# A bidirectional state-space branch in an encoder block: its output from scanned states times powers, contracted with C on the chip, in place of output tables kept in DRAM; turns and input products in 64-column halves

## The chip, the cores and the metric

One Trainium2 chip, all 8 cores, one program on each. A core computes the whole first half of the block for all 528 tokens and the rest for its own 64 tokens; the cores exchange nothing. Time is the device time of the slowest core in microseconds.

## The reference

The input has 512 tokens of width 1024, in front of which 16 learned tokens are put (T = 528). One block is computed, and the last norm:

```
h = h + 0.5 * swiglu(rmsnorm(h))                 # 1024 -> 2816 -> 1024
h = h + mixer(rmsnorm(h))
h = h + 0.5 * swiglu(rmsnorm(h))
out = rmsnorm(h)[16:]

mixer: q, k, v, u, g_s, g_a = split(h @ w_in)
       y_attn = windowed attention(q, k, v)      # 16 heads, 4 of keys, window 128, ALiBi, sinks
       y_ssm  = z * sigmoid(z @ w_glu),  z = gelu(y + D*u)
       merged = sigmoid(g_s) * (y_ssm @ w_branch_ssm) + sigmoid(g_a) * (y_attn @ w_branch_attn)
       return merged @ w_out
```

The state-space layer has 32 groups of 16 channels (u has 512), 64 complex states in each group and direction, forward and backward. With lb = exp(lam*dt) and bb the scaled B:

```
x_t = lb * x_(t-1) + bb @ u_t          (the backward one runs from the last token)
y_t = real(C @ x_t), both directions added
```

## The kernel before

**Stages.** Feed-forward 1 for all 528 tokens, each product split in three parts of fp32r (lines 798 and 1554); projection of u, k and v for all tokens, the same way; then the core's own 64 tokens: q and the gates (`own_chunk`, 6 blocks of 512 columns, 2 chunks each), state-space layer, 8 attention tiles of two heads, GLU, branch projections, output projection, feed-forward 2, norm. Weights come in chunks of 128x2048 float32 (1 MiB) over SyncE's queue into some 18 slots (`weight_chunk`); a chunk's issue waits until the one before it in its slot has been used. Two slots (w1's and the next one's place) open when all input products are taken (`sin_mm`), five when all four outputs are (`y_mm`). Behind the attention tiles 43 chunks are streamed: 4 and 2 of the branches, 4 of the output projection, 22 up and 11 down.

**Turns.** In a stream the tokens are the stationary operand (64 columns) and the weights the moving one; the even and odd rows of K go to the two halves of the array (`half_of`), so a block leaves two 64x512 parts. `evacuate` copies them to SBUF and `turn` adds and transposes them: 4 matmuls, each with 128 columns of the copy as stationary operand and `fold` (128x64) as the moving one.

**The state-space layer** works in 4 blocks (`KS`) of 8 groups (`GB`), in chunks of 8 tokens (`CHUNK`), 66 chunks in all (`NCH`). While feed-forward 1 runs, VectorE makes three kinds of tables for each block, one every 7 chunks of weights, in the order 1, 2, 3, 0 (`MADE`): the input kernels `w1`, the output kernels `kern` (C times the powers of lb for 8 tokens), and by lags the products inside a chunk (`toep`). GpSimd writes them to DRAM (`w1_kept`, `cp_kept`, `toep_kept`); `kern` and `w1` of block 0, made last, stay in place. Later the layer goes:

- `u_tile` on VectorE puts u in place; ScalarE writes the 4 blocks to DRAM (`regroup_out`) and reads them back with 8 tokens x 16 channels on the partitions (`regroup_in`, runs of 264 bytes): block 0 by itself, then blocks 1 to 3. Each set is 8 DMAs.
- `ssm_input(i)`, TensorE: 16 matmuls of a 128-column kernel with U (66 columns), real and imaginary part. They lie between the own chunks, behind the values' chunk (`value_tile`).
- `state_inputs(i)`, ScalarE: 6 copies to `sin_`, two buffers. Behind both `regroup_in` in ScalarE's list.
- `scan(i)`, VectorE: products with phases (`cmul`), two scans along the chunks, four products that turn the used states back (`tu`), then `sx`, two buffers: for i it waits for `ssm_output(i - 2)`.
- `ssm_output(i)`, TensorE: for each half of the block's groups two matmuls of `sx` with the output kernels (`cpb`, 512 columns) and one of the own u with `toep`. One of four groups' rows is used.
- `y_out` on ScalarE picks the rows, `turn_y` on TensorE puts them in place; ScalarE copies and squares y for the GELU; VectorE does the rest of it between attention tiles.

GpSimd's list, in order: `phases_in`, `input_kernel_in(1)`, `output_kernels_in(0)`, `phases_in(1)`, `output_kernels_in(1)`, `spread_decay` twice; own part of U; `input_kernel_in(2)` and `(3)` (each waits for `sin_mm` of the one two before); phases and decays 2 and 3; `output_kernels_in(2)` and `(3)`, which read a 1 MiB table and a 0.5 MiB lag table each and wait for `y_mm` 1 and 2.

## Time and profile before

| | |
|---|---|
| time, 3 runs | 695.54, 699.01, 710.7 us; median 699.01 |
| profiled execution, its own time | 694.42 us |
| its span, core 3, the slowest | 692.7 us (all cores 684.5 to 692.7) |
| TensorE busy | 650.9 us, 94% |
| VectorE, ScalarE, GpSimd busy | 374.4, 180.9, 127.6 us |
| DMA | 125.7 MB; share of the 16 engines in slices below |

The span is that from the first to the last instruction of core 3; 1.7 us of the execution's time lie around it. TensorE's matmul ends are modelled, so a full TensorE in a row can still wait. A float32 matmul stands as two records. In rows of stretches the columns are: the stretch, its length, then busy time and number of instructions of TensorE, its weight loads, VectorE, ScalarE, GpSimd, then the granted clock (1.00 is full speed), the busy share of the 16 DMA engines and GB/s. In a timeline a bracket holds the idle time before the instruction and what ended it.

### The profile page before, as it was taken

The page shows a single profiled execution, that of the slowest core. Times are in us where ns is not written, and L with a number is a line of the kernel's source. Part 1 is how long each engine was busy: PE and PEld are TensorE (multiplying, and loading weights), DVE is VectorE, ACT ScalarE, POOL GpSimd, SP SyncE. Part 2 cuts the span into 40 slices and gives each one's busy share as a digit, 9 for nine tenths or more (in the row PEclk, how much of TensorE's full clock was granted, in tenths as well). Part 3 has the DMA queues.
Part 4 walks back from the last instruction along what each step waited for, and adds up shares of the span by engine and source line. Part 5 has one row for each costly group of instructions (what it writes and reads, how often), then busy time and mean ns, then how long its engine had stood idle before and what let it go on. Part 6 is the DMA issues. An engine that isn't in the chain of part 4 may idle for free.

```text
span 692.7 us, 11778 instructions; the slowest of 8 cores (684.5 to 692.7 us)
## 1 busy us (share of the span) xinstructions
PE 650.9 (94%) x5045; PEld 554.9 (80%) x5045; DVE 374.4 (54%) x579; ACT 180.9 (26%) x262; POOL 127.6 (18%) x279
## 2 busy tenths in 40 slices
PE   3799998999999999999999999998989887999996
PEld 3799998999999999999999999998565445444433
DVE  3754447875694757857588754442095635122111
ACT  3535213133122223142222243111322234210000
POOL 3588972000240032000200020110010000000000
PEclk9899999999999999999999999999978998999998
DMA  8633333333556636245243227898999989999990
GB/s 224 147 76 101 87 94 74 108 84 104 161 149 173 193 88 153 84 142 164 70 121 85 80 63 196 246 313 240 247 330 327 331 276 307 318 317 317 330 324 17
DMA packets 124067, 125.71 MB, mean 181 GB/s; under 512 B 16464, under 2 KB 93520, under 8 KB 122480
## 3 DMA queue, kind: packets, MB, share of 16 engines
q1 hardware_dynamic: 106944, 100.15, 50.1%
q0 software_dynamic: 6016, 22.57, 9.3%
q10 hardware_dynamic: 11056, 2.25, 2.1%
q8 instruction: 40, 0.66, 0.4%
q14 instruction: 11, 0.09, 0.1%
HBM read 112.84 MB, written 12.09 MB: 180 GB/s over the span
## 4 chain that ended last, share of the span: by engine, by line
PE 64%; issue 12%; POOL 9%; DMA 7%; DVE 3%; ACTq 3%; ACT 2%; POOLq 0%; SPq 0%; DVEq 0%
PE PS L798 48%; PE PS L810 6%; POOL prm L572 3%; DMA u_regroup<-scan_tmp 3%; ACTq L1409 2%; PE PS L1039 2%; DMA w<-w_kept 2%; DMA toep<-toep_kept 2%; PE PS L819 2%; DMA x_nat<-in_tokens 1%; PE PS L1056 1%; PE PS L864 1%; POOL prm L581 1%; PE PS L1058 1%; POOL prm L576 1%
## 5 line engine op out<-in xcount | busy, mean ns | idle before, releaser
L798 PE MATMUL PS<-xh,wh 128*128 128x264 f32 x800 | 165.8, 289 | 4.8 <-DVE ring_lo L1751 3.1
L798 PE MATMUL PS<-xl,wh 128*128 128x264 f32 x800 | 165.0, 288 | 0.0
L798 PE MATMUL PS<-xh,ring_lo 128*128 128x264 f32 x800 | 164.9, 288 | 0.0
L798 PEld LDWEIGHTS PS<-xh,wh 128*128 128x128 f32 x800 | 126.1, 191 | 6.2 <-issue 4.1
L798 PEld LDWEIGHTS PS<-xh,ring_lo 128*128 128x128 f32 x800 | 126.1, 192 | 0.0
L798 PEld LDWEIGHTS PS<-xl,wh 128*128 128x128 f32 x800 | 125.8, 191 | 0.0
L1554 DVE TENSOR_TENSOR ring_lo<-ring,wh 128x2048 fp32r<-128x2048 f32 (+1 forms) x41 | 83.6, 2038 | 37.6 <-ACT wh L1272 37.4
L1272 ACT ACTIVATE wh<-ring 128x2048 fp32r<-128x2048 f32 (+1 forms) x41 | 69.6, 1697 | 68.0 <-PE PS L798 47.3
L798 PE MATMUL PS<-gh,wh 128*128 128x264 f32 x352 | 71.8, 286 | 1.3 <-issue 1.3
L798 PE MATMUL PS<-gl,wh 128*128 128x264 f32 x352 | 71.7, 285 | 0.0
L798 PE MATMUL PS<-gh,ring_lo 128*128 128x264 f32 x352 | 71.6, 284 | 0.0
L798 PEld LDWEIGHTS PS<-gh,wh 128*128 128x128 f32 x352 | 54.4, 188 | 2.1 <-issue 2.1
L798 PEld LDWEIGHTS PS<-gh,ring_lo 128*128 128x128 f32 x352 | 54.6, 189 | 0.0
L798 PEld LDWEIGHTS PS<-gl,wh 128*128 128x128 f32 x352 | 54.5, 189 | 0.0
L1353 ACT ACTIVATE t<-t 128x528 f32<-128x528 f32 x22 | 14.2, 646 | 124.4 <-DVE t L1709 124.4
L819 PEld LDWEIGHTS PS<-fold,x_area 128*128 128x128 f32 x208 | 25.9, 196 | 17.9 <-issue 12.2
L1712 DVE TENSOR_TENSOR t<-PS,rstd_b 128x528 f32<-128x528 f32 x22 | 15.4, 702 | 41.5 <-PE PS L798 41.5
L726 POOL DMA_DIRECT2D toep_kept<-lag_row x32 | 19.1, 605 | 99.8 <-DVE lag_row L1632 99.8
L819 PE MATMUL PS<-fold,x_area 128*128 128x64 f32 x208 | 29.1, 286 | 2.0 <-ACT x_area L1285 1.9
L1934 DVE TENSOR_SCALAR x_area<-PS,rstd_o 128x512 f32<-128x512 f32 x11 | 8.3, 751 | 35.7 <-PE PS L810 34.8
L775 POOL TENSOR_TENSOR rstd_o<-var_o,expo 128x1 f32<-128x1 f32 x2 | 1.1, 562 | 142.7 <-DVE var_o L1908 142.7
L1728 DVE SCALAR_TENSOR_TENSOR hT<-PS,hT 128x528 f32<-128x528 f32 x16 | 11.3, 707 | 29.7 <-PE PS L798 29.1
(308 smaller groups left out, 822.0 us busy)
## 6 DMA issues: line engine op xcount, KB each, us to landing
ring<-in_ffn_w_gate SPq DMA_DIRECT2D x22, 512.0 KB, 12.1
ring<-in_ffn_w_up SPq DMA_DIRECT2D x22, 512.0 KB
ring<-in_ffn_w_down SPq DMA_DIRECT2D x16, 384.0 KB
ring<-in_ffn_w_down SPq DMA_DIRECT2D x16, 320.0 KB
ring<-in_w_in SPq DMA_DIRECT2D x5, 1024.0 KB
more<-in_ffn_w_up SPq DMA_DIRECT2D x5, 1024.0 KB
added<-in_w_in SPq DMA_DIRECT2D x4, 1024.0 KB
ring<-in_ffn_w_down SPq DMA_DIRECT2D x4, 1024.0 KB
```

Of the source, the lines that this page charges most:

```text
L572: step(pool.tensor_tensor(o, x0, x1, op))
L726: pool.dma_start(toep_dram[MADE[i], s].rearrange("c g n -> g c n"), krow[:, c0:c0 + P]).then_inc(toep_kept, 16)
L798: ins = pe.matmul(PS[:, bank + a, 0:HALF], w[:, cols], xt[:, k, a * HALF:(a + 1) * HALF], start=k == 0 and n == 0, stop=k == nk - 1 and n ...
L810: ins = pe.matmul(PS[half_of(k), bank, :], x(k), raw(c)[:, k * 512:(k + 1) * 512], start=first and k < 2, stop=last and k >= nk - 2)
L819: ins = pe.matmul(PS[:, TR_BANK[b], o:o + OWN], ev[:, b % 2, j * P:(j + 1) * P], fold[:], start=True, stop=True)
L1039: ins = pe.matmul(PS[:, bank + g // 4, (g % 4) * NCH:(g % 4 + 1) * NCH], w1b[par][:, ri, g, :], U[:, i * GB + g, :], start=True, stop=True)
L1272: act.activation(hi(c)[:, 0:words(c)], raw(c)[:, 0:words(c)], ACT.Copy).then_inc(w_hi, 1)
L1353: act.activation(t1[:, b], t1[:, b], ACT.Silu).then_inc(silu_done, 1)
L1409: act.dma_start(U[s * CH:(s + 1) * CH, gs, :], u_dram.rearrange("b g c s k -> s c (b g) k")[s][:, gs, :]).then_inc(u_in[later], 16)
L1554: ve.tensor_tensor(left(c)[:, 0:words(c)], raw(c)[:, 0:words(c)], as_f32(hi(c)[:, 0:words(c)]), ALU.subtract).then_inc(w_lo, 1)
L1712: ve.tensor_tensor(in_halves(t2[:, b]), pair_of(4 * b + 2), in_halves(rstd_b[:]), ALU.mult).then_inc(up_scaled, 1)
L1728: ve.scalar_tensor_tensor(out=h, in0=pair_of(down_bank(half, m)), scalar=0.5, in1=h, op0=ALU.mult, op1=ALU.add).then_inc(down_added, 1)
```

## The change

Four edits:

1. **No output tables in DRAM.** `cp_kept` and its waits are gone; `cT` (C, turned) is kept for all four blocks, and `cpw` (the powers) stays. `scan(i)` gets a tail: four products of 128x512 on VectorE, powers (real, imaginary) times states (real, imaginary), into one buffer `W` in `kern`'s place. It waits for `ssm_output(i - 1)`, and at i = 0 for the values' chunk, whose gathered tokens (`xk`) lie there now.
2. **C on the chip.** GpSimd makes `c_pair` (three copies of 128x128 for a block: real, imaginary, minus imaginary, with zeros between). `ssm_output(i)` is now 2 matmuls with `toep` and 32 short ones with 32 columns of `c_pair` and 64 of `W`, into bank 4; it waits for `q_ready` 2 at i = 0. `y_out` copies that part out, `values` waits for it, and VectorE adds it to the turned part and squares it, which ScalarE did.
3. **Halves.** `turn` and `ssm_input` use 64 columns of the stationary operand at a time: twice the matmuls.
4. **Order.** u is regrouped in two sets of 2 blocks. `ssm_input(0)` stands ahead of the values' chunk and `ssm_input(1)` ahead of the own chunks; inputs 2 and 3, the outputs and ScalarE's and GpSimd's lists follow.

```diff
@@ gpsimd
-            def output_kernels_in(i):
+            def toep_read(i):
                 after(pool, y_mm, i - 1)
-                if i:
-                    pool.dma_start(cpb[i % 2]..., cp_dram[i]).then_inc(cp_in[i % 2], 16)
                 pool.dma_start(toep[:, i % 2], toep_dram[i]...)
+            def pair_c(i):
+                after(pool, y_mm, i)
+                for n in (0, 1):
+                    pool.tensor_copy(c_pair[:, n, :, 0::2, :], cT[:, MADE.index(i), n]...)
+                pool.tensor_scalar(c_pair[:, 2, :, 0::2, :], cT[:, MADE.index(i), 1]...,
+                                   -1.0, None, ALU.mult).then_inc(c_paired, 1)
...
-            output_kernels_in(0)
+            toep_read(0)
             phases_in(1)
-            output_kernels_in(1)
+            toep_read(1)
             spread_decay(0)
             spread_decay(1)
+            step(pool.memset(c_pair[:], 0.0))
+            pair_c(0)
+            input_kernel_in(2)
...
-            input_kernel_in(2)
             input_kernel_in(3)
             phases_in(2)
             spread_decay(2)
+            toep_read(2)
+            pair_c(1)
             phases_in(3)
             spread_decay(3)
-            output_kernels_in(2)
-            output_kernels_in(3)
+            toep_read(3)
+            pair_c(2)
+            pair_c(3)
@@ tensor, turn
-                    ins = pe.matmul(PS[:, TR_BANK[b], o:o + OWN], ev[:, b % 2, j * P:(j + 1) * P], fold[:],
+                    for h in (0, 1):
+                        cols = slice((2 * j + h) * OWN, (2 * j + h + 1) * OWN)
+                        ins = pe.matmul(PS[half_of(h), TR_BANK[b], o:o + OWN], ev[:, b % 2, cols], fold[:], ...)
@@ tensor, ssm_input
-                        ins = pe.matmul(PS[:, bank + g // 4, ...], w1b[par][:, ri, g, :], U[:, i * GB + g, :], ...)
+                        for part in (F, B):
+                            ins = pe.matmul(PS[part, bank + g // 4, ...], w1b[par][:, ri, g, part], U[:, i * GB + g, :], ...)
@@ tensor, ssm_output
-                pe.wait_ge(sx_ready, i + 1)
-                after(pe, cp_in[par], 16 * ((i + 1) // 2))
...
-                    for ri in (0, 1):
-                        pe.matmul(o, sx[:, par, ri, four, :]..., cpb[par][:, ri, four, :]..., start=ri == 0, stop=False)
-                    ins = pe.matmul(o, u_own..., toep..., start=False, stop=True)
+                    pe.matmul(PS[q * 32:(q + 1) * 32, Y_BANK[i // 2], :], u_own..., toep..., start=True, stop=True)
+                if i == 0:
+                    pe.wait_ge(q_ready, 2)
+                pe.wait_ge(c_paired, i + 1)
+                pe.wait_ge(ahead_ready, i + 1)
+                for m in (0, 1):
+                    for n, c in enumerate((0, 0, 1, 2)):
+                        for j in range(GB // 2):
+                            ins = pe.matmul(PS[2 * CH * j:2 * CH * (j + 1), 4, i * OWN:(i + 1) * OWN],
+                                            c_pair[:, c, j, m:m + 2, :]..., W[:, n, 2 * j + m]...,
+                                            start=m == 0 and n == 0, stop=m == 1 and n == 3)
@@ tensor, order
+            ssm_input(0)
             chunk_ready(C_V)
...
             pe.wait_ge(xo_ready, 1)
+            ssm_input(1)
             own_chunk(0, 0)
...
             own_chunk(1, 1)
-            ssm_input(0)
+            ssm_input(2)
             turn_own(1)
-            ssm_input(1)
             own_chunk(2, 0)
             own_chunk(2, 1)
-            ssm_input(2)
+            ssm_output(0)
             turn_own(2)
+            ssm_input(3)
             own_chunk(3, 0)
             own_chunk(3, 1)
-            ssm_input(3)
-            ssm_output(0)
+            ssm_output(1)
             turn_own(3)
             own_chunk(4, 0)
             own_chunk(4, 1)
-            ssm_output(1)
+            ssm_output(2)
             scores(0)
             scores(1)
-            ssm_output(2)
+            turn_own(4)
             scores(2)
             scores(3)
             turn_y(0)
-            turn_own(4)
             ssm_output(3)
@@ scalar
             def regroup_in(later):
-                gs = slice(GB, GROUPS) if later else slice(0, GB)
-                act.wait_ge(u_out[later], 16 * (KS - 1) if later else 16)
+                gs = slice(later * 2 * GB, (later + 1) * 2 * GB)
+                act.wait_ge(u_out[later], 32)
...
+            state_inputs(0)
             values_out()
+            state_inputs(1)
             evacuate(B_Q)
             queries(0)
             evacuate(B_Q + 1)
-            state_inputs(0)
+            state_inputs(2)
             queries(1)
-            state_inputs(1)
             evacuate(B_GATE)
-            state_inputs(2)
             gates_out(0)
+            state_inputs(3)
@@ vector, end of scan(i)
+                ve.wait_ge(sx_ready, i + 1)
+                if i == 0:
+                    ve.wait_ge(chunk_done, C_V + 1)
+                after(ve, y_mm, i)
+                power = [cpw[:, q, i * GB:(i + 1) * GB].unsqueeze(3).to_broadcast([P, GB, CHUNK, OCH]) for q in (0, 1)]
+                state = [sx[:, par, r].unsqueeze(2).to_broadcast([P, GB, CHUNK, OCH]) for r in (0, 1)]
+                for n, (q, r) in enumerate(((0, 0), (1, 1), (0, 1), (1, 0))):
+                    ins = ve.tensor_tensor(W[:, n], power[q], state[r], ALU.mult)
+                ins.then_inc(ahead_ready, 1)
@@ vector, GELU at t == 1
+                    ve.wait_ge(y_turned, 2)
+                    tt(y1, y1, PS[:, 5, 0:KS * OWN], ALU.add)
+                    tt(arg[:], y1, y1, ALU.mult)
```

## Rows read from the trace of the kernel before

**Rows 1.** The page's second part, the span in 40 slices of 17.3 us.
```profile
DMA  8633333333556636245243227898999989999990
GB/s 224 147 76 101 87 94 74 108 84 104 161 149 173 193 88 153 84 142 164 70 121 85 80 63 196 246 313 240 247 330 327 331 276 307 318 317 317 330 324 17
```

**Rows 2.** Busy time in stretches of core 3: engines, granted clock, DMA share, GB/s.
```profile
475.00:480.00 5.00, 2.98 (x25) 2.78 (x24) 2.56 (x5) 0.00 (x0) 0.00 (x0) 1.00 0.42 88
...
480.00:500.00 20.00, 19.22 (x135) 13.75 (x133) 0.00 (x0) 4.11 (x10) 0.40 (x1) 1.00 1.13 244
...
510.00:525.00 15.00, 12.38 (x50) 9.87 (x52) 12.83 (x23) 2.92 (x7) 2.18 (x6) 0.55 1.01 335
...
555.00:565.00 10.00, 9.28 (x60) 3.57 (x61) 0.42 (x3) 2.48 (x9) 0.00 (x0) 0.83 0.73 252
...
585.00:590.00 5.00, 4.42 (x45) 2.84 (x47) 0.43 (x1) 3.71 (x6) 0.00 (x0) 1.00 0.81 250
...
590.00:670.00 80.00, 79.27 (x418) 34.81 (x416) 16.11 (x29) 7.54 (x14) 0.57 (x1) 1.00 0.99 320
670.00:675.00 5.00, 5.00 (x26) 1.72 (x24) 0.00 (x0) 0.00 (x0) 0.00 (x0) 1.00 0.85 341
```

**Rows 3.** Timeline of core 3, the end of the stream of weights: start, us, operation.
```profile
681.16 1.94 PE L1231 MATMUL PS<-more,ggs 128*64 128x512 f32 x8
...
683.10 1.09 ACT L1285 ACTIVATE x_area<-PS 128x512 f32<-128x512 f32 x2 [17.05 <-PE PS L1231]
```

**Rows 4.** DMA issues: out<-in, queue, count, size of one, median us to landing.
```profile
cpb<-cp_kept POOLq DMA_DIRECT2D x2, 1024.0 KB, 14.2
...
kern<-cp_kept POOLq DMA_DIRECT2D x1, 1024.0 KB, 9.2
```

**Rows 5.** Chain of waits of core 3, in order of time: start, us, what.
```profile
453.23 11.66 DMA u_regroup<-scan_tmp
...
496.33 3.73 PE PS L1039 x32
...
500.35 11.67 DMA w<-w_kept
...
512.06 7.09 PE PS L1039 x32
...
539.48 1.86 PE PS L1056 x6
...
543.88 11.32 DMA toep<-toep_kept
...
566.29 0.50 PE PS L1098 x12
...
587.20 1.03 PE PS L819 x8
```

**Rows 6.** Timeline of core 3: DMA issues, and TensorE at the values.
```profile
464.92 4.34 ACTq L1409 DMA_DIRECT2D U<-u_regroup  x8
...
476.81 12.87 ACTq L1409 DMA_DIRECT2D U<-u_regroup  x8
...
477.85 0.35 PE L1109 MATMUL PS<-ones,diag 1*128 1x1 f32 x2 [2.02 <-DVE kT L1810]
...
478.57 0.28 PE L1009 MATMUL PS<-ring_lo,xh 128*128 128x256 f32 x1
478.69 0.28 PE L1009 MATMUL PS<-wh,xl 128*128 128x256 f32 x1
...
560.78 0.39 SPq L482 DMA_DIRECT2D more_in<-in_w_out  x1
```

**Rows 7.** Timeline of core 3, VectorE's first and last operation of scan 0.
```profile
501.41 0.71 DVE L1545 TENSOR_TENSOR scan_tmp<-eb,sin_ 128x528 f32<-128x528 f32 x1 [23.81 <-ACT sin_ L1438]
...
509.12 0.22 DVE L1833 SCALAR_TENSOR_TENSOR sx<-tu 64x64 f32<-64x64 f32 x1
```

**Rows 8.** Timeline of core 3, one chunk at the lower clock.
```profile
521.42 3.68 PE L810 MATMUL PS<-wh_slot,sums 128*64 128x512 f32 x8 [0.56 <-ACT x_area L1448]
```

More of the change, by code:

```diff
@@ L308, in build @@
             den = sb("den", [P, TILES], stack=s2)
-        with ExitStack() as s2:
-            sb("to_sin", [P, 8 * GB * NCH + 6 * GB * P + 4 * GB * PCH + 2 * GB * NCH], stack=s2)
-            xk = [sb(f"xk_{n}", [P, KD, P], F32R, s2) for n in ("hi", "lo")]
+            sb("to_lag_row", [P, KEPT_AT - 20264], stack=s2)
+            sb("over_cT", [P, KS * 2 * P + 2 * GROUPS * CHUNK], stack=s2)
+            c_pair = sb("c_pair", [P, 3, GB // 2, 3, CH], stack=s2)
         xo = sums[:, 0:KD * OWN].rearrange("p (k n) -> p k n", k=KD)
@@ L315, in build @@
         with ExitStack() as s2:
+            sb("to_kern", [P, 2 * GB * P], stack=s2)
+            xk = [sb(f"xk_{n}", [P, KD, P], F32R, s2) for n in ("hi", "lo")]
+        with ExitStack() as s2:
             more_in = sb("more_in", [P, 2, CW], stack=s2)
-            y1 = sb("y1", [P, KS * OWN], stack=s2)
             arg = sb("arg", [P, KS * OWN], stack=s2)
@@ L427, in all_kept @@
         def all_kept(eng):
-            for s, n in ((w1_kept, KS - 1), (cp_kept, KS - 1), (phase_kept, KS)):
+            for s, n in ((w1_kept, KS - 1), (phase_kept, KS)):
                 eng.wait_ge(s, 16 * n)
@@ L884, in ssm_lags @@
                         for q, ri in ((0, 0), (2, 1)):
-                            ins = pe.matmul(PS[:, banks[2], 0:P], bb[:, q].rearrange("p g c -> p (g c)"), cT[:, ri, :],
+                            ins = pe.matmul(PS[:, banks[2], 0:P], bb[:, q].rearrange("p g c -> p (g c)"), cT[:, i, ri, :],
                                             start=ri == 0, stop=ri == 1)
@@ L1038, in ssm_input @@
                     for g in range(GB):
-                        ins = pe.matmul(PS[:, bank + g // 4, (g % 4) * NCH:(g % 4 + 1) * NCH],
-                                        w1b[par][:, ri, g, :], U[:, i * GB + g, :], start=True, stop=True)
+                        for part in (F, B):
+                            ins = pe.matmul(PS[part, bank + g // 4, (g % 4) * NCH:(g % 4 + 1) * NCH],
+                                            w1b[par][:, ri, g, part], U[:, i * GB + g, :], start=True, stop=True)
                     ins.then_inc(sin_mm, 1)
@@ L1654, in input_kernels @@
             def input_kernels(i, h):
-                if h == 0:
-                    after(ve, cp_kept, 16 * i)
                 cmul([kern[:, 0, halves[h]], kern[:, 1, halves[h]]],
@@ L1879, in _ @@
                     ve.wait_ge(y_ev, 2)
-                    link(ve.scalar_tensor_tensor(out=arg[:], in0=arg[:], scalar=1.0 / GELU_CUBIC, in1=y1[:], op0=ALU.add,
+                    ve.wait_ge(y_turned, 2)
+                    tt(y1, y1, PS[:, 5, 0:KS * OWN], ALU.add)
+                    tt(arg[:], y1, y1, ALU.mult)
+                    link(ve.scalar_tensor_tensor(out=arg[:], in0=arg[:], scalar=1.0 / GELU_CUBIC, in1=y1, op0=ALU.add,
                                                  op1=ALU.mult))
```

62 lines of the change are left out of this document (30 added, 32 removed).

## The prediction

> **What bounds the kernel now.** I read first the span cut in slices [rows 1], then the stretches of the slowest core [rows 2]. From about 430 us on, the 16 DMA engines have a busy share near 1.0 until 674.3 us (670 plus 0.85 of 5 us): the weights of everything behind the input projection are streamed once, 1 MiB to a chunk, at 320 to 341 GB/s. TensorE looks just as full between 590 and 670 us, 79.3 of 80 us. So there are two races to the same end, and a change must win both. The DMA ends at 674.3; the last chunk is used at 681.2, and its result starts its way out at 683.1 [rows 3]. So TensorE is the later of the two, by some 7 us, and the DMA has room for little more than that. DMA time is lost in three places [rows 2]: 475 to 480 us at a share of 0.42, 555 to 565 at 0.73 and 585 to 590 at 0.81; and 480 to 500 us is busy (1.13) at only 244 GB/s, as it carries the regrouping of u in short pieces.
>
> Then the chain of waits between 450 and 590 us [rows 5]: out and back through DRAM for u, a read of 11.7 us for the third block's input kernel (500.35), one of 11.3 us for the last lag table (543.88), which is asked for only when the second output has been taken. These waits set when the eight attention tiles can end, and so when TensorE begins the long stream.
>
> **What it takes off the DMA.** The three output tables (1 MiB each) are no longer read back in this stretch [rows 4]: 3 x 1.049 MB at 0.325 MB/us is 9.7 us. Writing them earlier lay beside matmuls at a DMA share well under 1 [rows 1] and is worth nothing. The holes at 555 and 585 us (10 x 0.27 + 5 x 0.19 = 3.7 us) come from slots that wait for the last output or the GLU chunk: the issue at 560.78 [rows 6] is the first behind that wait; with the outputs earlier they close. A new hole opens at 475 to 495 us: SyncE is stopped there until the values' chunk is done, and that now stands behind the first input product and its wait for u. The third block's input kernel, whose read is moved forward to there, fills 3 us of it. I put 3 us on this hole; ends 0 and 8. DMA end: 674.3 - 9.7 - 3.7 + 3 = 663.9.
>
> Behind the last byte there was 692.7 - 674.3 = 18.4 us. If TensorE waits for the last chunk, there is its landing (about 2 us, estimated; ends 1 and 3), half a chunk less what overlaps (0.5), and the same end part as now, 692.7 - 683.1 = 9.6 us, less two turns at 0.36 each: 11.4 us. The DMA race ends at 675.3.
>
> **Halves of 64 columns.** A turn of a 512-column block is 4 matmuls with 128-column weights, 8 records in 1.03 us [rows 5]. The nearest row to the new form is the values' matmul: 64 columns of weights, 64 of data, the two halves of the array in turn: 12 records in 0.50 us [rows 5], so 16 take 0.67 us. Saved 0.36 us a turn; the other end is the same matmul load rate as now, 2.06 us a turn. There are 20 turns in the stream behind the attention tiles (GLU, 6 of the branches and the output projection, 11 up, 2 down), 7.2 us, all on TensorE's path. An input product, 32 records in 3.73 us [rows 5], becomes 64 at 0.042, 2.7 us, four times; what that saves lies in the middle, where VectorE's scans set the end, and is not in the sum.
>
> The Trainium skill's page "TensorEngine Tiling (Array Packing)", section "Instruction Overhead", speaks against this: each matmul carries some 60 cycles, so a small dimension gains nothing from being tiled further, and the change doubles the number of matmuls. By that rule a turn would still have to be paid at 16 x 60 cycles, 0.4 us at 2.4 GHz (an estimate from that page), under the 0.67 us of the row, so both allow the gain.
>
> **Scanned states times powers.** Per block VectorE gets four products of 128x512. Their nearest row is the scan's own product of 128x528, 0.71 us [rows 7]: 2.6 to 2.8 us a block, 11 us in all. No row shows one with two repeated inputs; if that took twice the time it would be 11 us more on VectorE, and if none of it counted, nothing. On TensorE an output was six matmuls of 512 columns, some 3.6 us (the first 6 of 12 records take 1.86 [rows 5]); now it is two of them (about 1 us) and 32 short ones with 32-column weights and 64 columns of data, 64 records at the values' 0.042 us or, four column groups beside each other, less than half of it: 1.2 to 2.7 us. I count 2.5 in all, a gain of 1 us each, of which only the last one is in the sum below. The wait for a new output slot in the double-buffered state is gone, but the single buffer W makes the product of block i wait for the output of i - 1; behind that stand the next scan, and behind the last one the maxima of the first score tiles.
>
> **Where the middle ends.** The first scan began at 501.4, after 23.8 us of waiting for inputs [rows 7]. Now the first product goes ahead of the values' chunk, and its evacuation stands first in ScalarE's list behind the regrouping, whose issues held ScalarE until 489.7 [rows 6]. So the evacuation (2.5 us) ends near 492.5 and scanning starts 9 us earlier. A block is 7.8 us of scan (501.4 to 509.3 [rows 7]) and 2.8 of W: 4 x 10.6 + 0.7 for the picks of rows and groups, then the last output: 492.5 + 43.1 + 2.2 = 538, against 560.7. The lag table for it is read behind output 1, near 520, and lands near 531 by the 11.3 us of the row, under cover of the last scan; without that cover it would cost up to 11 us again. TensorE meanwhile gets a new wait, for u's first half. The outgoing pieces leave one behind the other from 453.2 on and the first landed at 464.9 [rows 5]; 8 reads twice the size then land near 478 to 484, and TensorE is ready at 476: a wait of 2 to 8 us, with the values and all own chunks queued behind it on TensorE. Behind the wait that ended at 512 us the clock stood at 0.55 over 510 to 525 [rows 2, 5], and a chunk cost 3.68 instead of 1.94 us [rows 8, 3]. That old wait (for the kernel of 500.35; the product behind it then took 7.09 us [rows 5]) goes; the new one may bring as much. I take 6 us for wait and clock together, so the last output stands at 544, 16 us sooner than before.
>
> The attention tiles behind it are unchanged but for 1 us (adding the two halves of y, and its square, now on VectorE). TensorE race: 692.7 - 16 + 1 - 7.2 = 670.5, ends 664 (no wait) and 678 (8 us wait, lower clock for all of the values).
>
> **The sum.** The later race is the DMA's, 675.3: 17.4 us off the span of 692.7. The profiled execution took 694.4, so it would be 677. The runs shown have a median of 699.0, 4.6 above the profiled one; I carry that over: 682 us.
>
> **Rivals.**
> 1. The regrouping bites. u's first half lands 10 us or more after TensorE is ready, the values run at the lower clock (72 matmuls started every 0.12 us [rows 6] make 8.6 us, and twice that at half the clock), SyncE stays stopped and the DMA empties. For it: the second batch of reads, three times the first one's size, held the engines from 476.8 to about 499 [rows 2, 6]. Against: twice the first batch is still less than the second. Both races move: 12 to 16 us more than counted on TensorE gives 682 to 687, on the DMA 5 to 8 more gives 680 to 683; the later one, with the 6.3 us between span and median run, 688 to 693. Chance 0.2.
> 2. The stream's clock. Now TensorE always has landed chunks before it. If it catches the DMA early in the stream it waits at every chunk, and the clock falls to the lower level: a chunk costs 3.68, more than the 3.2 us in which it lands. With a share f of the 43 chunks and 20 turns like that, 43 x 1.75 + 20 x 0.67 = 89 us more at f = 1. It decides from f = 0.25: then 22 us are added to 670.5 and the end is past 692.7. At f = 0.5 the span is 715 and the run 721. By the rates (2.1 us a chunk with its turn against 3.2, and about 13 chunks landed when the stream starts) TensorE catches up only some 80 us later, at the last five chunks. Chance 0.06. The Trainium skill's "TensorE: Matmul & The Clock Gate", section "HAM oscillation — how this bites in real kernels", describes just this for thin matmuls that wait for DMA at each step; the clock of 0.55 after a wait, in the row above, agrees in direction.
> 3. The halves don't run beside each other: a turn costs 2.06 us, so 20 turns add 20.6 in place of saving 7.2: 670.5 + 27.8 = 698, with the offset 704. The values' row speaks against. Chance 0.04.
> 4. The wait for u is short and the new hole stays shut, with 1 us less of landing: the DMA race gives 671.3, a run of 673 to 678 (the lower end if the 4.6 us don't carry over). Chance 0.1.
>
> **Chances.** My forecast, 676 to 688, has 0.6. A measurement tells about 2% (14 us) from no change, which puts the bound at 685. Most of the forecast, and rival 4, lie below it: 0.58. Within 2%: the rest of the forecast, rivals 1 and 3, and the mildest of 2, 0.37. Slower: rival 2 from f = 0.4 on, which is past 713: 0.05. The range is 671 to 696: all but rivals 2 and 3.
>
> **What would show it.** Turns at 0.6 to 0.7 us instead of 1.03. The last output near 544 (538 to 552). No share under 0.95 between 555 and 590 us. DMA over at about 664, and 11 to 12 us from there to the end in place of 18. TensorE waits of about 1.3 us for landed weights at the last chunks only. W products of 0.7 us. The wait for u ahead of the values at 2 to 8 us with a lower clock behind it. The forecast is wrong if the DMA empties by more than 8 us while SyncE waits for the values, if W makes VectorE later than TensorE at the last output, or if the last lag table lands after it.

## The result and the profile after

Beside four runs of the kernel before (median 698.44 us), four of the changed kernel had a median of 686.87 us (685.65 to 687.43): a ratio of 0.9846, 95% interval 0.981 to 0.9881. Two later sets of runs, on two chips, gave 0.9832 (0.9794 to 0.987) and 0.9797 (0.9776 to 0.9819). So the change saves 1.5 to 2.0%, where 682 us (2.4%) was forecast, in a range of 671 to 696. The prediction gave a chance of 0.58 to a gain of more than 2%, so the result lies in the part to which it gave 0.37. Ratios leave out executions in which the cores of one die ran at a lower granted clock; in e13 that was so in all of them (cores 0 to 3 at 0.87 to 0.94), so it has no ratio, and its cores 4 to 7 are compared. The profiled execution took 687.43 us, with a span of 685.6 on its slowest core, core 6 (674.0 to 685.6 over the eight).

The page's second part of the changed kernel, the granted clock, DMA share and rate in 40 slices of 17.1 us, answers to [rows 1]:

```profile
PEclk9999999999999999999999999999899689999998
DMA  8606422514255534524323324988889999999992
GB/s 218 157 1 151 115 63 62 154 43 140 65 141 154 172 96 108 158 62 146 82 75 119 85 71 117 270 263 238 216 259 319 321 309 314 311 312 311 318 350 105
```

The busy times in stretches of its core 6 answer to [rows 2]; the columns are the same:

```profile
475.00:480.00 5.00, 4.20 (x35) 3.99 (x33) 2.57 (x2) 1.92 (x1) 0.00 (x0) 1.00 1.06 177
480.00:500.00 20.00, 18.23 (x214) 16.66 (x216) 6.34 (x10) 6.25 (x16) 1.70 (x3) 0.83 0.80 196
510.00:525.00 15.00, 13.67 (x264) 7.28 (x262) 14.68 (x25) 5.71 (x15) 6.17 (x11) 1.00 1.01 331
555.00:565.00 10.00, 6.49 (x74) 4.63 (x72) 8.90 (x27) 5.32 (x17) 0.00 (x0) 0.82 0.97 310
585.00:590.00 5.00, 5.00 (x40) 1.90 (x36) 1.11 (x2) 0.23 (x1) 0.00 (x0) 1.00 0.98 300
590.00:665.00 75.00, 60.94 (x446) 23.30 (x442) 13.70 (x24) 4.68 (x9) 0.58 (x1) 0.98 1.00 318
665.00:670.00 5.00, 3.87 (x16) 1.14 (x16) 0.00 (x0) 0.00 (x0) 0.00 (x0) 1.00 1.01 415
670.00:675.00 5.00, 4.16 (x18) 1.47 (x19) 0.00 (x0) 0.00 (x0) 0.00 (x0) 1.00 0.44 179
```

TensorE was busy for 79.3 of 80 us in the long stream; now it is for 60.9 of 75, while the DMA share is 1.00 (0.99 before): the transfers are the later race. And the holes at 555 and 585 us are closed (0.97 and 0.98), while between 480 and 500 the share is 0.80, where it was 1.13. (SyncE stops 3.4 us later on this core than on core 3 before, so the stretches don't cover quite the same work.)

The timeline of core 6 from 464 to 500 us, the place of that hole: what ScalarE, SyncE, TensorE and VectorE do there [rows 6 and 7 before].

```profile
469.83 3.95 ACTq L1430 DMA_DIRECT2D U<-u_regroup  x8
473.82 1.56 ACTq L1423 DMA_DIRECT2D u_regroup<-scan_tmp  x2
475.48 1.92 ACT L1294 ACTIVATE wh<-ring 128x2048 fp32r<-128x2048 f32 x1 [16.50 <-issue]
479.67 0.51 SPq L483 DMA_DIRECT2D wh_slot<-in_w_in  x1
480.21 12.80 ACTq L1430 DMA_DIRECT2D U<-u_regroup  x8
481.77 2.76 PE L1053 MATMUL PS<-U,w 128*64 128x66 f32 x64 [2.57 <-DVE kT L1827]
...
485.78 0.42 PE L1022 MATMUL PS<-ring_lo,xh 128*128 128x256 f32 x1
...
495.84 0.71 DVE L1564 TENSOR_TENSOR scan_tmp<-eb,sin_ 128x528 f32<-128x528 f32 x1 [13.56 <-ACT sin_ L1459]
496.13 0.39 SPq L483 DMA_DIRECT2D ring<-in_w_in  x1
496.56 5.22 SPq L487 DMA_DIRECT2D x_area<-in_key_distance  x6
```

Read it from the end. SyncE issues nothing from 480.2 to 496.1 us, since its next chunk goes where the values' chunk lies. In core 3 of the kernel before these were 476.8 and 487.2:

```profile
476.29 0.51 SPq L482 DMA_DIRECT2D wh_slot<-in_w_in  x1
487.16 0.39 SPq L482 DMA_DIRECT2D ring<-in_w_in  x1
```

SyncE stands 15.9 us instead of 10.4. The 5.5 us more are mostly the first input product (2.8 us here, 2.1 at full clock) and the values' product itself, which takes 10.7 us instead of 8.8: at a clock of 0.52 from 485 to 490 us its matmuls start 0.21 us apart instead of 0.12. Ahead of both lies a wait for the keys (2.57 us, where core 3 had one of 2.02 before). The keys are late because VectorE must first finish the values' split, and ScalarE began its part of that at 475.48, behind 5.5 us of issuing for the regrouping.

The DMA engines are not idle all this time. In the stretches from SyncE's stop to its resuming and from there to the last byte, core 3 before and core 6 after:

```profile
476.80:487.16 10.36, 9.31 (x78) 9.20 (x80) 0.79 (x2) 0.00 (x0) 0.00 (x0) 1.00 0.91 223
487.16:673.78 186.62, 172.49 (x1010) 88.80 (x1012) 68.97 (x157) 42.25 (x102) 6.66 (x14) 0.94 0.99 314
...
480.18:496.13 15.95, 14.36 (x142) 14.12 (x144) 2.36 (x5) 2.55 (x6) 0.58 (x1) 0.79 0.92 230
495.00:500.00 5.00, 5.00 (x84) 3.54 (x84) 4.10 (x6) 4.48 (x13) 1.12 (x2) 1.00 0.43 70
496.13:671.66 175.53, 150.79 (x1516) 73.56 (x1516) 80.52 (x175) 39.15 (x96) 12.01 (x20) 0.93 0.98 312
```

While SyncE stands, the queues of the other engines keep the share at 0.92; it is low just behind that (0.43 from 495 to 500 us), where SyncE issues one chunk, then six small transfers for 5.2 us, and the next weights only at 501.8. No run tests what that order costs.

The end of core 6, with the waits for landed weights; answers to [rows 3]:

```profile
649.04 1.94 PE L1253 MATMUL PS<-added,ggs 128*64 128x512 f32 x8 [1.41 <-DMA added<-in_ffn_w_down]
...
665.17 1.94 PE L1253 MATMUL PS<-ring,ggs 128*64 128x512 f32 x8 [1.49 <-DMA ring<-in_ffn_w_down]
667.70 1.94 PE L1253 MATMUL PS<-wh_slot,ggs 128*64 128x512 f32 x8 [0.60 <-DMA wh_slot<-in_ffn_w_down]
670.26 1.94 PE L1253 MATMUL PS<-ring,ggs 128*64 128x512 f32 x8 [0.62 <-DMA ring<-in_ffn_w_down]
672.77 1.94 PE L1253 MATMUL PS<-more_in,ggs 128*64 128x512 f32 x8 [0.58 <-DMA more_in<-in_ffn_w_down]
674.51 2.61 PE L1253 MATMUL PS<-more,ggs 128*64 128x512 f32 x8
676.45 1.31 ACT L1307 ACTIVATE x_area<-PS 128x512 f32<-128x512 f32 x2 [28.50 <-PE PS L1253]
```

**One number for each core.** For every core I took from the timeline the moment at which SyncE resumes, and from DMA shares in stretches of 1 us the moment at which the stream's transfers end (where the share falls off, to within 0.5 us; it is called the last byte below, though a share under 0.5 goes on for 1 to 3 us more). In the changed kernel's first trace SyncE resumes at 485.0 to 496.1 us and the transfers end at 660.5 to 671.7; the distance is 175.2 to 177.8 us on all eight (correlation 0.96, slope 0.96). In its second trace it is 171.3 to 173.3 (correlation 0.99, slope 1.04). In the kernel before it was 182.1 to 187.0, and SyncE resumed at 482.6 to 487.2. So in the first trace after the change a core's end is the moment at which SyncE resumes, plus 175 to 178, plus 14. The mean over the cores went 8.1 us down in the distance and 4.0 up in the moment; on the slowest cores of the two traces it went 11.1 down (186.6 to 175.5) and 8.9 up. Of the 8.9, 3.4 lie ahead of the stop: SyncE stops at 480.2 us on core 6 and at 476.8 on core 3 before (means over the cores: 476.9 and 475.6), and nothing shows that the change did that.

The bytes say why the distance holds. Rate times length, added up over stretches of 1 us, gives 60.6 MB from SyncE's stop to the last byte in the kernel before, as the mean over the cores, and 58.4 after. In every run of the changed kernel with all its transfers (e1, e3, e4, e7 to e9, e11 to e13) it is 58.1 to 58.5 MB, and in e6, with the table reads, 60.5. The parts before and behind the resuming add up to it: 2.2 and 58.5 MB before, 3.2 and 55.2 after. A longer stand during which the other queues have nothing left to move therefore comes out whole at the end; a shorter one leaves more of their bytes for later.

How long SyncE stands follows TensorE's wait ahead of the first input product: without a wait 9.7 to 10.3 us (four of the eight cores), with one of 0.69 to 2.84 us whose clock stays up 11.0 and 13.2, and 15.6 and 15.9 where the wait of 3.95 or 2.57 us is followed by a lower clock. The slowest core sets the time, so two cores of this kind are enough.

### The profile page after: what moved, and what is told of

Same layout as the page of the kernel before. It is cut to its first block, busy times and chain, and to the rows that moved or that the text cites. A ratio compares the mean times of both kernels' runs of the same rounds, so it can differ in the third digit from the quotient of the medians.

```text
span 685.6 us, 12924 instructions; the slowest of 8 cores (674.0 to 685.6 us)
## 1 busy us (share of the span) xinstructions
PE 628.4 (92%) x5605; PEld 541.1 (79%) x5605; DVE 385.6 (56%) x597; ACT 180.5 (26%) x262; POOL 133.7 (20%) x286
## 4 chain that ended last, share of the span: by engine, by line
PE 58%; issue 14%; DVE 8%; DMA 7%; POOL 6%; ACTq 3%; ACT 2%; POOLq 0%; DVEq 0%; SPq 0%
PE PS L810 47%; PE PS L822 4%; DMA mask<-in_ssm_mask 3%; DMA u_regroup<-scan_tmp 3%; ACTq L1430 2%; POOL prm L573 2%; DMA x_nat<-in_tokens 1%; POOL prm L582 1%; DVE sin_ L1840 1%; DVE kern L1860 1%; PE PS L877 1%; PE PS L1101 1%; PE PS L892 1%; DVE xl L1587 1%; DVE scan_tmp L1558 1%
## 5 line engine op out<-in xcount | busy, mean ns | idle before, releaser
L810 PEld LDWEIGHTS PS<-xh,ring_lo 128*128 128x128 f32 x800 | 124.5, 189 | 0.0
L810 PEld LDWEIGHTS PS<-xl,wh 128*128 128x128 f32 x800 | 124.4, 189 | 0.0
L1374 ACT ACTIVATE t<-t 128x528 f32<-128x528 f32 x22 | 14.2, 646 | 126.4 <-DVE t L1726 126.3
L833 PEld LDWEIGHTS PS<-fold,x_area 128*64 128x64 f32 x416 | 16.4, 144 | 14.4 <-issue 8.8
L1379 ACT ACTIVATE gh<-t 128x528 fp32r<-128x528 f32 x22 | 14.2, 646 | 46.4 <-DVE t L1733 46.4
```

The costliest lines, as they stand in the source:

```text
L810: ins = pe.matmul(PS[:, bank + a, 0:HALF], w[:, cols], xt[:, k, a * HALF:(a + 1) * HALF], start=k == 0 and n == 0, stop=k == nk - 1 and n ...
L833: ins = pe.matmul(PS[half_of(h), TR_BANK[b], o:o + OWN], ev[:, b % 2, cols], fold[:], start=True, stop=True)
L1374: act.activation(t1[:, b], t1[:, b], ACT.Silu).then_inc(silu_done, 1)
L1379: act.activation(gh[:, f % FH, :], t2[:, b], ACT.Copy).then_inc(gh_ready, 1)
```

## The experiments

Every kernel was timed in five rounds beside the kernel before. Lack means the sum of 1 minus the DMA share over stretches of 1 us, a share above 1 taken as 1, as a mean over the cores.

| run | median, us | before beside it | ratio, 95% interval |
|---|---|---|---|
| e1, changed kernel | 681.44 | 693.08 | 0.9832 (0.9794 to 0.987) |
| e3, whole columns | 686.09 | 693.08 | 0.9885 (0.9846 to 0.9923) |
| e4, values first | 683.09 | 693.08 | 0.9847 (0.9806 to 0.9889) |
| e5, six half chunks | 674.23 | 700.17 | 0.9626 (0.959 to 0.9662) |
| e6, halves alone | 691.98 | 700.17 | 0.9879 (0.9842 to 0.9917) |
| e7, split first | 684.53 | 700.17 | 0.9776 (0.9738 to 0.9814) |
| e8, both orders | 685.64 | 700.17 | 0.9789 (0.9755 to 0.9823) |
| e9, changed kernel | 686.77 | 701.82 | 0.9797 (0.9776 to 0.9819) |
| e10, no table reads | 696.14 | 701.82 | 0.9927 (0.9903 to 0.9952) |
| e11, long runs | 685.35 | 701.82 | 0.9768 (0.9747 to 0.9788) |
| e12, split and scan early | 686.9 | 701.82 | 0.979 (0.9767 to 0.9814) |
| e13, values twice | 703.46 | 713.68 | none |

**e1 and e9: the changed kernel again.** No edit.

> The changed kernel unaltered, as the measure for the runs beside it. Every theory expects 686 to 688 us, and on its slowest core the last weight byte at 664 to 672 us and 12.9 to 14.3 us from there to the end of the span, as in the first profile of it.

The ratio is that of the first comparison, but the level is another, so the 686 to 688 us were missed. The last byte came at 656.8 to 666.8 us and the rest took 13.6 to 14.7 us. The four slowest cores are those with a wait of 3.0 to 3.9 us for the keys; SyncE stood 14.9 to 17.0 us there, 9.3 to 10.3 on the others.

> The changed kernel unaltered, beside the runs of this call. A ratio of 0.983 to 0.985 to the kernel before, as twice already. On each core the last byte 172 to 178 us behind the moment at which SyncE resumes after the values' product, and the slowest core one of those on which SyncE stood 15 us or more.

Half missed, and of use by that. The distance is 171.6 to 174.8 us, but no core stood over 12.9 us: SyncE stopped 4.6 us later than in e1 (480.1 against 475.5, means of eight), TensorE came later to the keys, and ScalarE's split was mostly in time. The slowest core (6) stood only 10.3 us, but was the one on which SyncE stopped last, at 483.5: what counts is the moment of resuming, not the stand alone. The ratio is the best of the three, outside the expected 0.983 to 0.985.

**e5: fewer bytes.** The rest of the kernel is that of after.

```
+ nk = 2 if 73 <= c < 79 else 4
- weight_chunk(c, [cols_of(c, 0, 512, (ffn2_w_gate[0], ffn2_w_up[0])[j % 2], 4 * k, 4, j // 2 * 512)])
+ weight_chunk(c, [cols_of(c, 0, 512, (ffn2_w_gate[0], ffn2_w_up[0])[j % 2], 4 * k, nk, j // 2 * 512)])
```

> The changed kernel, but the six up and gate chunks of the second FFN that come into buffers used before load two of their four row blocks (the products run on the rest of what the buffer held, so the output is not the reference's): 6 x 0.524 MB = 3.1 MB fewer, nothing else altered. Theory A, the transfers decide the end: at 0.325 MB/us the last byte comes 9.7 us sooner; the time falls by 6 to 9.7 us, less if TensorE has fewer waits than that to give (they are 1.4 to 3 us at each of the last chunks). Theory B, the engines' chain decides: 0 to 1 us less.

Theory A. The time is 10.3 us under e7's beside it, and by the ratios 12 to 15 us under the changed kernel's, where theory B allowed 1. It is more than the 9.7 of the bytes, the upper end of that theory: the distance from SyncE's resuming to the last byte is 160.5 to 165.2 us, in the mean 13.6 less than in e7. That is 3.8 MB less, 12 us at 0.317 MB/us: 3.1 MB were cut, and 0.6 passed while SyncE stood (3.2 MB, in e7, which has an edit of its own, 2.7). The rest is a rate 1% higher. The end of core 7, its slowest, in stretches:

```profile
640.00:655.00 15.00, 10.14 (x43) 3.09 (x45) 0.00 (x0) 0.00 (x0) 0.00 (x0) 1.00 1.01 345
655.00:660.00 5.00, 3.79 (x18) 1.14 (x16) 0.00 (x0) 0.00 (x0) 0.00 (x0) 1.00 0.87 351
660.00:665.00 5.00, 4.97 (x42) 2.23 (x40) 0.31 (x1) 1.19 (x2) 0.00 (x0) 1.00 0.06 21
```

Even here TensorE is busy for only 10.1 of 15 us, and the transfers throughout (1.01). So the TensorE race ends at 672.3 or earlier (the slowest span); the 670.5 of the sum is compatible with that, but not shown by it.

**e3: whole columns**, for the turns and the input products.

```
- for part in (F, B):
-     ins = pe.matmul(PS[part, bank + g // 4, ...], w1b[par][:, ri, g, part], U[:, i * GB + g, :], ...)
+ ins = pe.matmul(PS[:, bank + g // 4, ...], w1b[par][:, ri, g, :], U[:, i * GB + g, :], ...)
- for h in (0, 1):
-     ins = pe.matmul(PS[half_of(h), TR_BANK[b], o:o + OWN], ev[:, b % 2, cols], fold[:], ...)
+ ins = pe.matmul(PS[:, TR_BANK[b], o:o + OWN], ev[:, b % 2, j * P:(j + 1) * P], fold[:], ...)
```

> The changed kernel with the turn and the input product back in one matmul of 128 columns each, everything else as it is. Turns go from 0.67 back to 1.03 us (20 of them, 7.2 us) and the input products from 2.1 to 3.7 us a step. Theory A, the transfers decide: the first part comes later by the input products, but the waits for weights at the end absorb it: 0 to 2 us more than the changed kernel. Theory B, TensorE decides: 7 to 9 us more, 694 to 696 us.

Neither: 4.65 us more by the medians, though the intervals of the ratios overlap. From the last byte to the end it took 14.2 us, as in e1 (14.1), so the 20 slower turns cost nothing that reaches the end. The loss is at the head. On three cores the wait for the keys lowered the clock and the whole product ran under it. Core 5, TensorE and SyncE:

```profile
475.31 0.50 SPq L483 DMA_DIRECT2D wh_slot<-in_w_in  x1
...
478.43 7.02 PE L1051 MATMUL PS<-U,w 128*128 128x66 f32 x32 [3.58 <-DVE kT L1825]
...
497.72 0.39 SPq L483 DMA_DIRECT2D ring<-in_w_in  x1
```

SyncE stands 21.9 us; in e1, with the halves, such a product took 3.1 to 3.6 us and SyncE stood up to 17.0. The distance to the end stayed at 170.3 to 173.6.

**e4: the values' product first.**

```
- ssm_input(0)
  chunk_ready(C_V)
  ...
- ssm_input(1)
+ ssm_input(0)
  own_chunk(0, 0)
  own_chunk(0, 1)
+ ssm_input(1)
```

ScalarE's list is reordered to match (`values_out` ahead of `state_inputs(0)`, `evacuate(B_Q)` ahead of `state_inputs(1)`).

> The changed kernel with the values' product of the attention ahead of both input products of the SSM. Theory C, the hole in the transfers between 475 and 500 us comes from SyncE, which does not issue the next chunks until the values' product has released their buffers: the values' product starts 4 us sooner (the two input products' 2 x 2.1 us), the hole is 2 to 4 us smaller and the last byte comes that much sooner; 2 to 4 us less than the changed kernel, if what the scans lose (they start about 10 us later) stays covered. Theory D, the transfers lose time wherever many short packets pass at once, whatever the order: 0 us, and the later scans may add up to 3 us.

1.65 us slower than e1, intervals that overlap, lack 7.8 us between 460 and 500 (e1: 6.9). On six cores SyncE stood 9.3 to 10.0 us, but where the keys were late TensorE had nothing to fill the wait with. Core 7, the slowest, in stretches:

```profile
475.00:480.00 5.00, 0.26 (x2) 0.23 (x2) 4.51 (x5) 0.00 (x0) 0.00 (x0) 0.89 0.61 143
480.00:490.00 10.00, 10.00 (x64) 9.98 (x64) 0.00 (x0) 0.00 (x0) 0.00 (x0) 0.71 0.86 198
490.00:495.00 5.00, 5.00 (x87) 3.98 (x87) 0.00 (x0) 3.11 (x9) 0.97 (x2) 1.00 0.32 64
```

TensorE idles 4.7 us, then runs at the lower clock, and SyncE stands 15.7 us. In the mean SyncE resumed 2.2 us sooner than in e1 (486.2 for 488.4), but the last byte came only 0.2 sooner: 2.5 MB passed while it stood instead of 3.3, and the difference was left for later, some 2.5 us at 0.32 MB/us. So theory C had the place right, and its gain does not arrive.

**e7: the split ahead of the issues**, on ScalarE.

```
  regroup_out(1)
+ split_hi(C_V)
  regroup_in(0)
  regroup_out(2)
  regroup_out(3)
- split_hi(C_V)
  regroup_in(1)
```

> The changed kernel; ScalarE splits the values' weight chunk ahead of issuing the first read of the regrouped input (and the last two writes), instead of behind it. In the first trace of the changed kernel the split began at 475.5 us, behind 5.5 us of issuing; TensorE then stood 2.6 us for the keys, its clock fell to half for 5 us or more and SyncE issued nothing from 479.7 to 496.1 us. Theory F, this queue order makes the hole: the split begins near 469, TensorE stands 1.3 to 2 us, the clock stays up, SyncE resumes 3 to 5 us sooner, the transfers' lack between 460 and 500 us falls from 6.6 to 7 us to about 4, and the time by 2 to 4 us. Theory G, the hole comes from the regrouping's short packets: lack and time as before it, or 1 us worse since the first read is issued 2 us later.

Core 2, the slowest, from 466 us on:

```profile
466.79 1.92 ACT L1294 ACTIVATE wh<-ring 128x2048 fp32r<-128x2048 f32 x1 [8.72 <-PE PS L810]
467.99 4.33 ACTq L1430 DMA_DIRECT2D U<-u_regroup  x8
...
479.66 2.10 PE L1053 MATMUL PS<-U,w 128*64 128x66 f32 x64
480.19 0.57 SPq L483 DMA_DIRECT2D wh_slot<-in_w_in  x1
491.00 0.39 SPq L483 DMA_DIRECT2D ring<-in_w_in  x1
```

The split begins at 466.8, no core waits for the keys any more, and SyncE stands 8.7 to 10.6 us on all eight. That part of theory F is shown. The lack between 460 and 500 us is still 6.6, so the rest of it is not this wait: until the values' chunk is done no buffer is free for SyncE's next chunk, wait or none. In the time, e7 is at 0.9776; against the three ratios of the changed kernel the gain would be 0.2 to 0.7% and the intervals overlap. I call it the remedy of a wait that some executions have, and no proven gain.

**e8: both orders.**

> Both edits: ScalarE splits the values' chunk before it issues the first read, and TensorE runs the values' product ahead of the first two input products. With the values first alone SyncE stood 16.2 us (475.5 to 491.7) because TensorE idled 4.7 us for the keys and then ran at half clock. Theory F: the wait is 1.3 to 2 us, the product takes 8 to 9 us, SyncE stands 11 us as in the kernel before, the last byte comes 3 to 5 us sooner than in the changed kernel and the time is 3 to 5 us less, if the later scans stay covered. Theory G: no change.

SyncE stood 9.3 us on six cores, 11.2 and 11.6 on the others, and still the time is that of e7 or 1 us more: the distance to the last byte grew to 175.3 to 179.0 (e7: 174.2 to 178.5), and the lack between 460 and 500 to 7.8. Here 2.3 MB passed while SyncE stood, less than in any other of these orders. Theory F's 3 to 5 us did not come.

**e6 and e10: the parts, each alone on the kernel before.** e6 makes the edit of e3 the other way round; e10 drops the table reads:

```
- if i:
-     pool.dma_start(cpb[i % 2].rearrange("p q g n -> p (q g n)"), cp_dram[i]).then_inc(cp_in[i % 2], 16)
...
- after(pe, cp_in[par], 16 * ((i + 1) // 2))
...
- cpb[par][:, ri, four, :].rearrange("p g n -> p (g n)"), start=ri == 0, stop=False)
+ cpb[0][:, ri, four, :].rearrange("p g n -> p (g n)"), start=ri == 0, stop=False)
```

> The kernel before with the turns and the input products in 64-column halves, nothing else. Turns fall from 1.03 to 0.6 to 0.7 us (20 of them: 7 us of TensorE in all) and the input products from 3.7 to 2.1 us. Theory A: its last use of a weight comes 7 us behind the last byte, so the time falls until the transfers decide, by 3 to 6 us. Theory B, TensorE decides all the way: 7 to 9 us less. Theory E, the halves give nothing that reaches the end: 0 to 1 us.

> The kernel before without the three reads of the output tables (3 x 1.049 MB); the outputs of all four blocks use the first block's table, so the output is not the reference's. The 128-column turns stay. Theory A with the two races: the transfers end about 9 us sooner, but TensorE's chain is the later one there and gains only what it loses at the holes: 1 to 4 us less, ratio 0.994 to 0.998. Theory E', the transfers decided already before the change: 8 to 10 us less, ratio about 0.987.

The halves alone are worth 8.2 us (5.8 to 11.1 by the interval), the table reads alone 5.7 by the medians (3.4 to 6.8). The sum, 13.9, is what the whole change gave beside e10 (15.1 by the medians, 0.9797 by the ratio: 14.2). Both parts alone gave more than theory A allowed: e6 has 8.2 against 3 to 6, in the range of theory B, with an interval that just reaches A's; e10 has 5.7 against 1 to 4, and its interval too reaches A's. In e6 the time from the last byte to the end fell from 18.3 to 14.1 us and TensorE waits for landed weights, so the two races have met. It had more than the 7.2 us of the turns to give, as the four input products are shorter too: the last output began 5.1 us sooner than in the trace of the kernel before (means 549.5 and 554.6, on different chips). The end of its core 1:

```profile
677.43 1.94 PE L1233 MATMUL PS<-more_in,ggs 128*64 128x512 f32 x8 [1.22 <-DMA more_in<-in_ffn_w_down]
679.17 2.64 PE L1233 MATMUL PS<-more,ggs 128*64 128x512 f32 x8
```

In e10 it is the other way: TensorE is the later race, 20.1 us pass behind the last byte in the mean, and part of the bytes saved comes back as holes: the lack between 500 and 600 us is 6.1 (4.1 in the kernel before), and on core 6, the slowest, SyncE issued nothing from 546.0 to 561.9 us, stopped for a buffer. TensorE's race gained something as well: the last lag tables, no longer behind table reads, landed in 7.6 to 8.4 us on the three cores read, where they took 11.2 to 11.8 in the kernel before.

```profile
540.00:565.00 25.00, 24.17 (x169) 12.28 (x170) 13.66 (x36) 6.47 (x18) 1.06 (x2) 1.00 0.68 216
565.00:590.00 25.00, 20.13 (x175) 12.03 (x171) 14.92 (x46) 11.22 (x35) 0.00 (x0) 0.86 0.96 307
590.00:670.00 80.00, 79.27 (x411) 35.08 (x413) 16.49 (x29) 9.57 (x16) 0.57 (x1) 0.98 1.00 317
```

**e11: long runs.**

```
- act.dma_start(U[s * CH:(s + 1) * CH, gs, :],
-               u_dram.rearrange("b g c s k -> s c (b g) k")[s][:, gs, :])
+ act.dma_start(U[s * CH:(s + 1) * CH, gs, :].rearrange("p (b g) k -> p b (g k)", b=2),
+               u_dram.rearrange("b g c s k -> (g c) b (s k)")[s * CH:(s + 1) * CH, 2 * later:2 * later + 2])
```

> The changed kernel; the regrouped input is read back in runs of 2112 B instead of 264 B (the same bytes, each into other rows than the kernel's, so the output is not the reference's). ScalarE's issuing of the second read, 8 to 13 us, shrinks to 2 to 5 us. Theory G, the short packets make the hole between 460 and 500 us: the lack there falls from 6.6 to about 4 us and the time by 3 to 6 us. Theory F, the hole is set by the end of the values' product: SyncE resumes at the same time, save what the split of the values' chunk gains from shorter issuing ahead of it: 1 to 3 us less.

On core 0 the second read takes ScalarE 4.47 us to issue; on the eight cores it is 3.6 to 5.3 us. In e9 it took 11.2 and 12.0 us on two cores, but 3.8 to 4.8 on the other six, so only some cores had anything to gain:

```profile
473.57 1.92 ACT L1294 ACTIVATE wh<-ring 128x2048 fp32r<-128x2048 f32 x1 [15.65 <-issue]
477.72 4.47 ACTq L1430 DMA_DIRECT2D U<-u_regroup  x8
```

The lack between 460 and 500 us is 8.6 (e9: 7.5), SyncE stood 9.2 to 10.8 us, and the ratio is 0.3% under e9's with intervals that overlap. Theory G falls: the short packets are not what makes the hole.

**e12: split first and scan early.** The edit of e7, and:

```
  state_inputs(0)
+ regroup_in(1)
+ all_kept(act)
  values_out()
```

with VectorE waiting for the regrouping's writes ahead of its first scan, as it writes over their source.

> The changed kernel with two orders altered on ScalarE: the values' chunk is split ahead of the first read of the regrouped input, and the first block's states are evacuated ahead of issuing the second read (VectorE waits for the regrouping's writes instead). With the split alone some cores still let TensorE idle 3.5 to 8 us behind the values' product, since the states stood 8 to 13 us behind the issuing. Theory F, only the end of the values' product counts for the transfers: as the split alone, ratio 0.976 to 0.979. Theory H, the idle stretch behind it also delays the chunks that SyncE issues next: TensorE goes on without a wait, the lack between 490 and 500 us shrinks, 2 to 3 us less than the split alone, ratio 0.973 to 0.976.

The first scan began at 484.8 us in the mean (481.9 to 487.7), in e7 at 490.3 and in e9 at 486.1. The ratio is that of the unaltered kernel beside it (0.979 and 0.9797) and no better than e7's (0.9776). Theory H falls: 5.5 us on the scans against e7 are worth nothing once the transfers set the end.

**e13: the values' product twice.**

```
- for t in range(KTILES):
+ for t in (*range(KTILES), *range(KTILES)):
      ins = value_tile(t)
```

> The changed kernel with the values' product (72 matmuls of 256 columns, 0.117 us apart in the trace at full clock: 8.4 us) computed twice in place; the output is the same. SyncE then stands about 8.4 us longer. Theory F, the transfers' end hangs one to one on the moment at which SyncE resumes: resume, last byte and the time all 7.5 to 9 us later, ratio 0.992 to 0.997; the distance from resume to last byte stays at 172 to 178 us. Rival, the loss is made good later: the lack from 500 to 655 us is 3.5 us and would shrink to near zero, so the time rises by 5 us or less. In the kernel before, 8 us more at this place would have stood against a TensorE chain that ended 7 us behind the transfers.

SyncE of core 7, one of the four compared:

```profile
475.88 0.50 SPq L483 DMA_DIRECT2D wh_slot<-in_w_in  x1
501.00 0.39 SPq L483 DMA_DIRECT2D ring<-in_w_in  x1
```

On cores 4 to 7 SyncE stood 18.4 to 24.6 us, and the last byte came 170.4 to 172.9 us behind its resuming: the distance held. The slowest of the four cores had a median of 687.2 us against 692.1 for the kernel before, 0.993; the same quotient was 0.984 in e1 and 0.978 in e9. The delay of 8.4 us cost 6 to 10 us. Nothing made it good. On these four cores 3.6 MB passed while SyncE stood, only 0.4 more than in the first trace: the other queues had little left to move.

## Why the prediction was right, and where it was not

- **Two races, and the DMA's becomes the later one**: right. e5 (fewer bytes, 10.3 us less), e3 (slower turns, nothing at the end) and the waits for landed weights show it. That the two parts need each other is seen in the traces of e6 and e10, not in their times: each alone gave more than two races allow by the sum, and together no more than both alone (13.9 and 14.2 us). Why stays open.
- **Bytes**: 9.7 us for three tables and 3.7 for the holes were to shorten the stream by 13.4. From SyncE's stop to the last byte 60.6 MB became 58.4 in the mean: 2.2 MB less, which is two tables (2.10 MB), some 7 us. The read of the other one had been issued long before the stop, at 450.8 us on core 3:

```profile
450.81 0.53 POOL L748 DMA_DIRECT2D cpb<-cp_kept  x1
```

SyncE's stop came no sooner without it (475.6 us before, 476.9 after, in the mean), so its bytes bought nothing. The holes did close, but I had read them from core 3, the slowest; the mean lack between 500 and 600 us was 4.1 and became 2.6, which is 1.5 us and not 3.7.
- **The step that was mis-sized: "I put 3 us on this hole"**, the stop of SyncE until the values are done. In DMA time lost between 460 and 500 us it is 4.7 us on the slowest core (3.5 on core 3 before, 8.2 on core 6) and 2.4 in the mean (4.2 and 6.6), so the 3 us hold for the mean and not for the core that sets the time. The product ahead of the values was counted, and so were the bytes moved into the stop (1.0 MB in the mean); the wait for the keys behind ScalarE's issues, and the clock behind that wait, were not. The DMA's end is 671.7 us on core 6 where 663.9 was forecast. Between core 3 before and core 6 after, the 7.8 us are, as an estimate from the rates and shares: 2.4 by the bytes, 1.1 by the holes, 1.7 by this hole, and 3.4 by a stop that comes later on core 6 and was in no term (0.5 go back, as the end before is 673.8 by this measure and not 674.3). The place and the chain of causes (SyncE stopped, values at the lower clock) are those of rival 1, but its condition is not: u's first half did not make TensorE wait; at most 0.2 us has u as its releaser, in e7. (The 2.84 us on core 2 have no releaser in the trace.)
- **Behind the last byte**: 11.4 forecast, 13.9 on core 6. The end part is 9.15 us as counted (8.9). But the last two chunks are used one after the other, 1.74 and 1.94 us, when both have landed; I had counted half of one. That is 4.8 us from the last byte to the end of the last product, in place of 2.5.
- **The sum** gave 677 for the profiled execution, which took 687.4: 7.8 us by the DMA's end, 2.5 by what is behind it. The 4.6 us added for the distance from profiled execution to median had no counterpart (the median, 686.9, lies under the profiled execution). So the 4.9 us that separate 682 from 686.9 are two misses of opposite sign, and that the forecast came this close is in part luck.
- **Halves**: turns take 0.63 to 0.69 us (0.67 forecast), and the input product 2.09 us, under the 2.7 forecast. That is on cores whose clock stayed at 1.00, where its 64 records (two to each float32 matmul) start 0.033 us apart. The 7.2 us of turns lie within e6's interval, which also holds the shorter input products. The Trainium skill's page "TensorEngine Tiling (Array Packing)", section "Instruction Overhead", gives every matmul an overhead of some 60 cycles, which makes 0.025 us at 2.4 GHz as an estimate from that page. The trace agrees in so far as its 0.033 us lie above that.
- **W and the output**: sixteen products were busy for 11.4 us on core 6, as counted (11), but 3.2 us in each of the first two blocks and 2.5 in the last two. A block of scan and W takes 11.8, 11.5, 10.6 and 10.6 us, where 10.6 was forecast. The 64 records with C take 1.06 us, under the lower end of 1.2.
- **The middle**: the last output of core 6 ends at 544.2 us, forecast 544; on other cores it comes from 529.0 on. The first scan of core 6 began at 495.84, not 492.5, as ScalarE issued until 493.0; on the other cores it began at 480 to 492. And e12 shows that this term did not matter: only TensorE's race has it.
- **The other rivals**: the stream's clock stayed at 0.98 over 590 to 665 us (rival 2), with waits of 0.6 to 1.5 us at the last chunks; a turn took 0.63 to 0.69 us and not 2.06 (rival 3); the hole did not stay shut (rival 4).

## What to carry to other kernels

When a stream of transfers sets the end and its buffers are full at one point, find the instruction that frees the next buffer: what delays it delays the end, on the core that is worst off (e13: 8.4 us cost 6 to 10). Bringing it forward is worth less, as far as other queues used the stop for transfers that then come later (e4, e8). Ahead of that instruction look at what is queued on the other engines, DMA issues too, since a wait of 3 us there may also cost the clock (e1). When bytes are taken away, count those that lie behind the last stop. And read a hole or a wait on all cores before it is priced from one.

## What the runs showed of the hardware that I had not expected

- Issuing 8 reads in runs of 264 bytes held ScalarE for 4 to 15 us (12.80 on core 6 from 480.21 on, 14.89 on core 0 of e7; 3.8 to 4.8 for the second set on six cores of e9), and the same bytes in runs of 2112 for 3.6 to 5.3 on all eight cores (e11).
- Waits of nearly the same length ahead of the same matmuls had different consequences: 2.57 us was followed by a granted clock of 0.52 on core 6 of the first trace, and by 1.00 throughout on core 2 of e9.
- At the lower clock the input product in whole columns took 7.02 us, nearly twice its 3.73 [rows 5]; in halves 3.1 to 3.6 us, against 2.09.
- The changed kernel stood at 681 us on one chip (e1) and 687 on another (e9), the kernel before at 693 and 702.
